# Stick-breaking units: running products over pairs of keys, and the rotary rows of the sparse keys in two copies

### Which function is being tuned?

```python
def stick_breaking_attention(q, k, v):
    ...
        z = jnp.einsum('bqhd,bkhd->bhqk', qb, k).astype(jnp.float32) * scale
        log1m = jnp.where(mask, jax.nn.log_sigmoid(-z), 0.0)
        after = lax.cumsum(log1m, axis=3, reverse=True) - log1m
        a = jnp.where(mask, jnp.exp(jax.nn.log_sigmoid(z) + after), 0.0)
        return jnp.einsum('bhqk,bkhd->bqhd', a.astype(v.dtype), v)
```

### Which lines change?

A stick unit now makes its running products over pairs of keys. GpSimd first multiplies the shares of the even keys by the remainders of their odd neighbours (`carried`). VectorE multiplies the remainders of each pair into one (`twice`, half as wide), and scans those. GpSimd then multiplies both shares of a pair by the running product of the pairs behind, in one instruction for each head, with the product repeated over the two keys. The sigmoids of the unit after next wait for `doubled` and `carried` in place of `scanned`. The rotary rows go to all four parts of `dk` in one copy for each half of the partitions, two in all, later in the stage.

```diff
--- before.py
+++ after.py
@@ -1297,18 +1297,19 @@
 
         def rotary(self, dve, u):
 
-            if not 0 <= u < 8:
+            if not 0 <= u < 2:
                 return
-            m, p0 = u // 2, u % 2 * HD
-            dve.wait_ge(self.taken.h, m + 1)
-            dve.tensor_copy(self.dk[p0:p0 + ROT, m, :], self.shared[KR_AT:KR_AT + ROT, :]).then_inc(self.keyed.h, 1)
+            p0 = u * HD
+            dve.wait_ge(self.taken.h, NT)
+            rows_ = self.shared[KR_AT:KR_AT + ROT, :].rearrange("p (o n) -> p o n", o=1).broadcast_to([ROT, NT, S])
+            dve.tensor_copy(self.dk[p0:p0 + ROT, :, :], rows_).then_inc(self.keyed.h, 1)
 
     def attend(units, lam=None, early=None):
 
         U = len(units)
         SETS, TURN, COPY, SUM = 2, 3, 4, 5
-        scored, readied, stuck, barred, exped, inved, scanned, normed, halved, merged, flipped, ptaken, weighed, otaken = (
-            sig(n) for n in ("scored", "readied", "stuck", "barred", "exped", "inved", "scanned", "normed", "halved", "merged", "flipped", "ptaken",
+        scored, readied, stuck, carried, doubled, barred, exped, inved, scanned, normed, halved, merged, flipped, ptaken, weighed, otaken = (
+            sig(n) for n in ("scored", "readied", "stuck", "carried", "doubled", "barred", "exped", "inved", "scanned", "normed", "halved", "merged", "flipped", "ptaken",
                              "weighed", "otaken"))
         sticks = [u for u in range(U) if units[u].sticking]
         softs = [u for u in range(U) if not units[u].sticking]
@@ -1352,7 +1353,8 @@
             pt = [sb(ctx, f"pt{i}", [P, 2, S]) for i in range(2)]
             mx = [sb(ctx, f"mx{i}", [P, 3, 2]) for i in range(4)]
             half = [sb(ctx, f"half{i}", [P, S]) for i in range(2)] if pairs else None
-            rest = [sb(ctx, f"rest{i}", [P, 2, S]) for i in range(2)] if sticks else None
+            rest = [sb(ctx, f"rest{i}", [P, 2, S // 2]) for i in range(2)] if sticks else None
+            twice = [sb(ctx, f"twice{i}", [P, 2, S // 2]) for i in range(2)] if sticks else None
 
             def pool_part(pool):
                 for u, x in enumerate(units):
@@ -1360,8 +1362,15 @@
                     if u in MORE:
                         split_lo(pool, state["s"] + AHEAD + MORE.index(u))
                     if x.sticking:
+                        wait_ready(pool, u)
+                        carried.by(pool.tensor_tensor(e[:, :, 0:w:2], e[:, :, 0:w:2], sm[u % 2][:, :, 1:w:2], ALU.mult))
                         pool.wait_ge(scanned.h, sticks.index(u) + 1)
-                        normed.by(pool.tensor_tensor(e[:, :, 0:w - 1], e[:, :, 0:w - 1], rest[u % 2][:, :, 1:w], ALU.mult))
+                        pool.wait_ge(carried.h, sticks.index(u) + 1)
+                        for g in range(2):
+                            y = e[:, g, 0:w - 2].rearrange("p (j t) -> p j t", t=2)
+                            z = rest[u % 2][:, g, 1:w // 2].rearrange("p (j o) -> p j o", o=1).broadcast_to([P, w // 2 - 1, 2])
+                            ins = pool.tensor_tensor(y, y, z, ALU.mult)
+                        normed.by(ins)
                     elif x.paired:
                         pool.wait_ge(inved.h, softs.index(u) + 1)
                         n = pairs.index(u)
@@ -1398,7 +1407,7 @@
                         if i >= SETS:
                             wait_ready(pe, i - SETS)
                         if early and not x.sticking:
-                            pe.wait_ge(early.keyed.h, 2 * (softs.index(i) // NT) + 2)
+                            pe.wait_ge(early.keyed.h, 2)
                         for c0 in range(0, w, 2 * P):
                             c1 = min(c0 + 2 * P, w)
                             for g, (q, k) in enumerate(x.maps):
@@ -1449,7 +1458,7 @@
                                 chain(ins)
                         if not x.sticking:
                             if i >= 2 and units[i - 2].sticking:
-                                dve.wait_ge(scanned.h, sticks.index(i - 2) + 1)
+                                dve.wait_ge(carried.h, sticks.index(i - 2) + 1)
                             elif i >= 2:
                                 dve.wait_ge(exped.h, softs.index(i - 2) + 1)
                             for g in range(2):
@@ -1463,7 +1472,7 @@
                         dve.wait_ge(weighed.h, u + 1)
                         otaken.by(dve.tensor_copy(units[u].out, bank[OUT][:, 0:P]))
                     if early:
-                        early.rotary(dve, i - SUM)
+                        early.rotary(dve, i - SUM - NT)
                     u = i - 1
                     if 0 <= u < U:
                         x, w = units[u], units[u].w
@@ -1471,9 +1480,12 @@
                             wait_ready(dve, u)
                             if sticks.index(u) >= 2:
                                 dve.wait_ge(normed.h, whole_.index(u) - 1)
+                            h = w // 2
+                            doubled.by(dve.tensor_tensor(twice[u % 2][:, :, 0:h], sm[u % 2][:, :, 0:w:2], sm[u % 2][:, :, 1:w:2], ALU.mult))
+                            dve.wait_ge(doubled.h, sticks.index(u) + 1)
                             for g in range(2):
-                                back = sm[u % 2][:, g, 0:w][:, ::-1]
-                                ins = dve.tensor_tensor_scan(rest[u % 2][:, g, 0:w][:, ::-1], back, back, 1.0, ALU.mult, ALU.min)
+                                back = twice[u % 2][:, g, 0:h][:, ::-1]
+                                ins = dve.tensor_tensor_scan(rest[u % 2][:, g, 0:h][:, ::-1], back, back, 1.0, ALU.mult, ALU.min)
                             scanned.by(ins)
                         else:
                             dve.wait_ge(exped.h, softs.index(u) + 1)
@@ -1512,7 +1524,8 @@
                             b0, n = 2 * (i % SETS), sticks.index(i)
                             act.wait_ge(barred.h, n + 1)
                             if n >= 2:
-                                act.wait_ge(scanned.h, n - 1)
+                                act.wait_ge(doubled.h, n - 1)
+                                act.wait_ge(carried.h, n - 1)
                             z = banks[:, b0:b0 + 2, 0:w]
                             act.activation(sm[i % 2][:, :, 0:w], z, ACT.Sigmoid, scale=-HD ** -0.5)
                             ins = act.activation(ex[i % 4][:, :, 0:w], z, ACT.Sigmoid, scale=HD ** -0.5)
```

### What does the profiler show before the change?

One profiled execution on the slowest core, in us unless ns is written; L12 is line 12 of the kernel. 1 busy time (PEld: TensorE's weight loads), 2 busy tenths in 40 slices (PEclk: granted clock), 3 DMA queues, 4 the chain that ended last, 5 costly groups with the idle time before them and its releaser, 6 DMA issues. The chain is left out here.

```text
span 2180.9 us, 34180 instructions
## 1 busy us (share of the span) xinstructions
PE 2094.5 (96%) x12670; PEld 1685.7 (77%) x12670; DVE 1203.5 (55%) x1934; ACT 858.4 (39%) x1347; POOL 976.4 (45%) x518
## 2 busy tenths in 40 slices
PE   8998899999999999999899999999998899999998
PEld 6667867788888888788668888888785578888887
DVE  5367437877427761461564777711596635777511
ACT  4454234333223332432664333323325643333332
POOL 5233013444534444386634444444565634444442
PEclk9999999999999999999999999999999999999999
DMA  5220012333332333243103333333331013333332
GB/s 153 61 60 22 9 52 78 88 100 100 106 87 88 96 97 101 76 135 97 40 1 97 87 96 96 90 101 97 99 94 52 11 39 89 96 96 96 93 95 91
DMA packets 344730, 177.91 MB, mean 82 GB/s; under 512 B 19756, under 2 KB 341671, under 8 KB 344495
## 3 DMA queue, kind: packets, MB, share of 16 engines
q1 hardware_dynamic: 343964, 174.22, 28.0%
q10 hardware_dynamic: 370, 2.20, 0.3%
q0 software_dynamic: 288, 0.03, 0.0%
HBM read 174.29 MB, written 2.13 MB: 81 GB/s over the span
## 5 line engine op out<-in xcount | busy, mean ns | idle before, releaser
L320 POOL TENSOR_TENSOR wlo<-raw,whi 128x1024 fp32r<-128x1024 f32 (+3 forms) x345 | 784.5, 2277 | 1046.7 <-ACT whi L1012 596.2
L333 PE MATMUL banks<-xhi,whi 128*128 128x512 f32 x1656 | 649.7, 392 | 2.5 <-DVE cb L1193 1.3
L335 PE MATMUL banks<-xhi,wlo 128*128 128x512 f32 x1656 | 645.2, 390 | 0.0
L334 PE MATMUL banks<-xlo,whi 128*128 128x512 f32 x1656 | 645.0, 389 | 0.0
L333 PEld LDWEIGHTS banks<-xhi,whi 128*128 128x128 f32 x1656 | 311.4, 188 | 71.0 <-issue 5.5
L335 PEld LDWEIGHTS banks<-xhi,wlo 128*128 128x128 f32 x1656 | 311.2, 188 | 65.4
L334 PEld LDWEIGHTS banks<-xlo,whi 128*128 128x128 f32 x1656 | 311.4, 188 | 64.0 <-issue 0.5
L1117 ACT ACTIVATE cb<-banks,conv 128x512 f32<-128x512 f32 x152 | 117.9, 778 | 440.1 <-DVE banks L1182 440.0
L1012 ACT ACTIVATE whi<-raw 128x1024 fp32r<-128x1024 f32 (+2 forms) x208 | 204.8, 989 | 178.2 <-DMA raw<-in_ffn_w_out_dram 74.9
L334 PE MATMUL banks<-glo,whi 128*128 128x512 f32 x608 | 236.5, 389 | 0.0
L333 PE MATMUL banks<-ghi,whi 128*128 128x512 f32 x608 | 236.5, 389 | 0.0
(11 more groups left out here) (477 smaller groups left out, 2499.5 us busy)
## 6 DMA issues: line engine op xcount, KB each, us to landing
raw<-in_ffn_w_in_dram SPq DMA_DIRECT2D x88, 512.0 KB, 3.9
raw<-in_w_ffn_up_dram SPq DMA_DIRECT2D x64, 512.0 KB, 4.1
raw<-in_w_ffn_down_dram SPq DMA_DIRECT2D x32, 512.0 KB, 3.8
raw<-in_ev_w_in_dram SPq DMA_DIRECT2D x25, 512.0 KB, 4.0
raw<-in_ffn_w_out_dram SPq DMA_DIRECT2D x32, 384.0 KB, 3.6
raw<-in_ffn_w_out_dram SPq DMA_DIRECT2D x32, 320.0 KB, 3.2
raw<-in_od_w_in_dram SPq DMA_DIRECT2D x19, 512.0 KB, 3.8
raw<-in_w_in_dram SPq DMA_DIRECT2D x16, 512.0 KB, 3.9
```

Source lines behind the costliest of these rows:

```text
L320: return pool.tensor_tensor(wlo[c][:, 0:n, :], raw[b][:, 0:n, :], whi[c][:, 0:n, :].bitcast(F32), ALU.subtract)
L333: pe.matmul(acc, whi[b][:, k, :], hi(k), start=first and k == 0, stop=False)
L334: pe.matmul(acc, whi[b][:, k, :], lo(k), start=False, stop=False)
L335: mm = pe.matmul(acc, wlo[b][:, k, :], hi(k), start=False, stop=last and k == n - 1)
```

### What were the times without the change?

| | |
|---|---|
| time, median of 3 runs | 2183.58 us (2181.12 to 2187.94) |
| the profiled execution | 2182.67 us, its span 2180.9 us |
| busy over the span: PE, VectorE (DVE) | 2094.5 us (96%), 1203.5 us (55%) |
| busy over the span: ScalarE (ACT), GpSimd (POOL) | 858.4 us (39%), 976.4 us (45%) |
| the 62 us from 1656 to 1718 us (the stick units): busy PE, DVE, ACT, POOL | 45.38, 50.84, 41.20, 28.26 us |

### Faster or slower?

Run time stayed within half a per cent, up by 0.26%.

The changed kernel takes 2191.22 us (median of 22 runs, 2184.45 to 2195.47), the kernel before 2185.92 us over as many (2181.12 to 2190.37). The ratio is 1.0026, with a 95% interval of 1.0019 to 1.0033: slower, clearly, and just inside 0.3%.

The account below looks back on a forecast made before the run. It took VectorE and GpSimd taking turns on SBUF in the last attention stage as the bound: 14.1 us a round for 11.5, four rounds at +2.6 making +10, less 1.5, rotary rows perhaps 0.5; 2192 us, range 2180 to 2203.

Parts of the forecast that it names:

- The two engines' work adds up: Last attention stage, stick units: VectorE's and GpSimd's work on SBUF operands takes turns, 11.5 us of a 13.6 us round.
- VectorE gains 1.1 us a round, GpSimd loses 3.7: Round of four stick units: halved scans 3.5 us plus pair product 1.6; GpSimd's products 9.0 us; together 14.1 for 11.5.
- Four rounds at +2.6 us, less 1.5 for what hides under other work: Last attention stage: four rounds make +10 us, less 1.5 for bars and copies under the longer products.
- The early product can't hide in GpSimd's idle time: GpSimd's queue: it stands behind the previous unit's last products, which wait for that unit's scan, then blocks the next scan.
- The rotary rows move perhaps 0.5 us: Rotary rows, as many columns in fewer copies: a shift of perhaps 0.5 us.
- The way to the other side: VectorE continues during GpSimd's strided, repeated-operand products; rounds end some 1.7 us sooner, 2177 us; chance of faster 0.18.

### Why was the prediction right in its direction and too high in its size?

**The main cause.** The change gives GpSimd one more product per unit on operands in SBUF, and while GpSimd runs such a product VectorE's scans, which read two operands in SBUF, lose most of that time (1.49 of 1.64 us before the change, 1.80 of 2.5 after it); a pair product beside GpSimd's last products took 1.05 us instead of 0.68. With that early product left out the changed kernel took 2180.08 us, 0.25% less than the kernel before; with it, 2191.22 us, 0.26% more. With a fill in its place, which reads nothing and is a little shorter (3.6 us a round for about 4.0), the ratio was 1.0000, and a pair of scans that had taken 3.07 us beside the early product took 1.81. Adding a product that no unit uses to the kernel before made it 0.29% slower, adding a fill there, which takes GpSimd longer than that product when both are free, 0.08%, not clear of noise.

So 0.51 points hang on the early product; about half of them go when it no longer reads. The other half stays with the fill, and its cause is open: what the traces show is that the unit's last product then waits in GpSimd's queue, and that ScalarE, whose sigmoids of the unit after next wait for `carried`, stood idle in two places for 5.0 us in all until the early product was done, and for 3.9 until the fill was. TensorE's clock, 0.97 in the stage before and 0.90 after, may have a part in the loss, but not the greater one: among runs with the same granted clock over the whole program (0.989, 0.990 and 0.992) the changed kernel took 4.1, 4.6 and 5.8 us longer on average (5 runs of it at each, 6 to 8 of the kernel before).

**The two engines' work adds up: right as a mechanism, with a size that was met by luck.** The prediction read from one overlap in the trace (1.49 us lost out of 1.64) that products of GpSimd and scans of VectorE on SBUF take turns. The Trainium skill, in "SBUF — State Buffer", section "Who interferes with whom", says that a VectorE instruction with two SBUF inputs contends with a GpSimd instruction that reads SBUF, "not with one that only writes it". The traces agree: 3.07 us for the scans beside the reading product, 1.81 beside the fill. In the one round at TensorE's full clock before and after, 13.63 us became 16.02, that is +2.4, where +2.6 had been forecast. Two errors cancel in that. With its terms as they measured when free, and some 1.5 us for the early product of 512 columns (an estimate: the narrower three lie 0.33 us apart), the same sum gives +3.9 a round; so about 1.5 us of it did not show in this round alone. And with eight rotary copies put back the same round, at full clock too, took 15.22 us, only 1.6 more than before the change.

**VectorE gains 1.1 us a round, GpSimd loses 3.7: right in sign, and the loss mis-sized.** The last products were as forecast (0.78, 1.23, 1.68 and 2.18 us, 5.9 a round for 6.0). The early one was put at 0.41, 0.64 and 0.86 us for 128, 256 and 384 columns, by the rate of the old product, and took 0.51, 0.85 and 1.18 when VectorE let it run; the one of 512 columns was never free of a neighbour. VectorE's pair products took 0.29, 0.41, 0.55 and 0.68 us when free, 1.9 a round for the 1.6 estimated.

**Four rounds at +2.6 us, less 1.5 for what hides under other work: the step that failed.** The forecast of 2192 us was 8.4 above the kernel's then known 2183.58; the medians differ by 5.3. (That 2192 lies so near the measured 2191.22 is luck as well: over 22 runs the kernel before took 2185.92.) With the terms as measured, +3.9 a round, four rounds give some 15.6 us, and the profiled stage grew by 7.1: about 8.5 us of it did not lengthen the stage, where 1.5 had been taken off. The early products, put too low by 1.1 us a round, made up for part of that. Only two of the four rounds grew by nearly the 2.6 us; the first two grew by 1.1 and 1.0. In round 2 VectorE had room: it lost the four rotary copies that stood there before (1.80 + 0.42 + 0.41 + 0.85 us, partly stalled), and it waited 6.6 us for TensorE's output products (1.40 + 2.02 + 1.96 + 1.18), so that much of the added GpSimd time fell on an idle neighbour. To multiply one round's deficit by four was wrong: round 2 also carries the expansion of the sparse keys and values, and there TensorE sets the pace (busy for 14.84 of 15.59 us), at a granted clock of 0.89 after the change and 1.00 before. In round 1 it doesn't (11.07 of 15.93), and why that round grew by only 1.1 isn't shown. The loss stayed just inside 0.3%, where the prediction had put 0.26, against 0.56 for a larger one.

**The early product can't hide in GpSimd's idle time: right in the main.** GpSimd's waits for scans fell from 33.2 to 14.3 us in the stage, yet the stage got longer: the new work went into what looked like idle time of GpSimd and came out as stalls of VectorE, which the profile counts as busy, except where VectorE itself was waiting, as in round 2.

**The rotary rows move perhaps 0.5 us: right.** With eight copies put back the ratio was again 1.0026.

**The way to the other side, that strided and repeated operands leave VectorE room: it wasn't so.** Beside the strided early product the scans took the 3.07 us above, and the last products with their repeated operand cost a pair of scans 0.5 us. With the early product on adjacent elements it was 15% shorter, still stalled the scans, and the ratio was 1.0035.

### What carries over to other kernels?

Before moving an elementwise product with two SBUF operands from VectorE to GpSimd, or adding one there, add both engines' times for such work in the loop and compare the sum with the loop's length, as an upper bound: here it gave +3.9 us a round and the rounds grew by 1.0 to 2.4. GpSimd's idle time isn't free when VectorE is scanning or multiplying out of SBUF in it. Here the halved scan was worth 0.25%, and the extra GpSimd product it needed cost 0.51%. Do that sum round by round, since rounds that wait for another engine swallow part of it.

### What did the runs show of the hardware that was not expected?

- GpSimd's fills don't hold up VectorE's scans (a pair took 1.81 us beside a fill and 1.82 at the same place without one), but they do hold up its copies from SBUF to SBUF: 3.12 us for a copy of 16x512 that takes 0.42 alone, behind a product and a fill. The Trainium skill, in "SBUF — State Buffer", section "Who interferes with whom", says of VectorE's copies in a mode that uses both ports that they contend with GpSimd, and makes no exception for writes. In which mode these copies ran no run shows.
- In the overlap that the prediction read GpSimd wasn't slowed, but in the changed kernel it was. An early product of 512 columns, by the estimate above some 1.5 us when free, took 2.03 beside a pair product and then a scan, while the pair product, which began just ahead of it, kept its 0.68:

```profile
1690.36 0.68 DVE L1484 TENSOR_TENSOR twice<-sm 128x512 f32<-128x512 f32 x1
1690.37 2.03 POOL L1366 TENSOR_TENSOR ex<-ex,sm 128x512 f32<-128x512 f32 x1
```

- GpSimd's product over 256 columns, with VectorE idle or out of its way, took three different times:

```profile
1681.65 0.85 POOL L1366 TENSOR_TENSOR ex<-ex,sm 128x256 f32<-128x256 f32 x1
```

  in the changed kernel (a step of two elements, in place, second operand from another tile), then on adjacent elements of the same two tiles

```profile
1679.94 0.73 POOL L1366 TENSOR_TENSOR ex<-ex,sm 128x256 f32<-128x256 f32 x1
```

  and then with the same step of two, both operands from one other tile and the result in a third:

```profile
1681.41 0.61 POOL L1369 TENSOR_TENSOR pad<-xT 128x256 f32<-128x256 f32 x1
```

  So the step of two by itself is not slow; what makes the other two slower wasn't tried. The repeated operand of the last products cost nothing (two of 510 columns in 2.18 us, one in 1.09 before).
- The 344 matmuls of the stage kept TensorE busy for 44.85 us before, at a granted clock of 0.97, and for 48.30 after, at 0.90. Both levels show in single rows. After it had waited 3.53 us for GpSimd's last product, TensorE's transposes of one unit in the changed kernel took 1.54 us at a granted clock of 0.50 (1.2 GHz); those of the same unit in the kernel before, after a wait of 2.14 us, took 0.87 at 1.00 (2.4 GHz):

```profile
1676.10 1.54 PE L1399 MATMUL banks<-cst,ex 128*128 128x128 f32 x6 [3.53 <-POOL ex L1372]
...
1671.33 0.87 PE L1390 MATMUL banks<-cst,ex 128*128 128x128 f32 x6 [2.14 <-POOL ex L1364]
```
